# Compression weights issued by GpSimd in a DMA queue of their own, in a layer on eight cores

### What is the reference?

```python
def nsa_compress(tok, pe, w1, w2):
    S = tok.shape[1]
    n_cmp = (S - CMP_LEN) // CMP_STRIDE + 1
    idx = jnp.arange(n_cmp)[:, None] * CMP_STRIDE + jnp.arange(CMP_LEN)[None, :]
    blocks = tok[:, idx] + pe[None, None, :, None, :]
    h = jax.nn.gelu(jnp.einsum('bnlhd,ldf->bnhf', blocks, w1))
    return jnp.einsum('bnhf,fd->bnhd', h, w2)
...
    kc = nsa_compress(k_c, pe_cmp_k, w_cmp_k1, w_cmp_k2)
    vc = nsa_compress(kv[:, :, 1], pe_cmp_v, w_cmp_v1, w_cmp_v2)
```

### What does the change do?

GpSimd issues the two `w2` loads and all eight compression pieces, in one step `cmp_load` after `cmp_blocks`. It waits for the slots as SyncE did. Each of the ten transfers has a semaphore of its own, so the slots' counts leave these pieces out, and TensorE waits for each on its own semaphore. SyncE skips them.

```diff
-LOADS = {"x0": 0, "x1": 1, "rope": 2, "mask": 10, "alpha": 51, "w2": 72, "mem": 39}
+LOADS = {"x0": 0, "x1": 1, "rope": 2, "mask": 10, "alpha": 51, "mem": 39}
...
-        rope_tables past_table level_table causal_table cmp_blocks.1 cmp_blocks.0 level_k level_q
+        rope_tables past_table level_table causal_table cmp_blocks.1 cmp_blocks.0 cmp_load level_k level_q
...
         slot[tick] = a
+        if job in ("cmp0", "cmp1"):
+            continue
         arrivals[a] += 16
...
-        alpha_in, w2_in = (sem(n) for n in ("alpha_in", "w2_in"))
+        alpha_in = sem("alpha_in")
+        w2_in = [sem(f"w2_in{kind}") for kind in range(2)]
+        cmp_in = {(f"cmp{kind}", s): sem(f"cmp{kind}_in{s}") for kind in range(2) for s in range(4)}
...
                 job, s = TICKS[tick]
-                if job == "mv":
+                if job in ("mv", "cmp0", "cmp1"):
                     return
...
-                if job.startswith("cmp"):
-                    w1 = (io["w_cmp_k1"], io["w_cmp_v1"])[int(job[3])]
-                    src = w1[0].rearrange("(c l) d f -> (l d) c f", l=2)[:, 4 * s:4 * s + 4, :]
-                    sp.dma_start(dst.rearrange("p (c f) -> p c f", c=4), src).then_inc(arrived, 16)
-                    return
...
-                if job != "mv":
+                if job in ("cmp0", "cmp1"):
+                    pe.wait_ge(cmp_in[(job, s)], 16)
+                elif job != "mv":
                     pe.wait_ge(raw_in[slot_of[tick]], slot_value[tick])
...
-                pe.wait_ge(w2_in, 16 * 2)
+                pe.wait_ge(w2_in[0], 16)
...
+            def cmp_load():
+
+                for kind, name in enumerate(("w_cmp_k2", "w_cmp_v2")):
+                    pool.dma_start(w2[:, kind, :, :], io[name][0].rearrange("(b f) d -> f b d", f=P)
+                                   ).then_inc(w2_in[kind], 16)
+                for tick in range(NTICK):
+                    job, s = TICKS[tick]
+                    if not job.startswith("cmp"):
+                        continue
+                    dst = raw_piece(tick)[:, 0:2 * NCOL].rearrange("p (c f) -> p c f", c=4)
+                    if slot_after[tick] >= 0:
+                        pool.wait_ge(piece_done.sem, piece_done.of(slot_after[tick]))
+                    w1 = (io["w_cmp_k1"], io["w_cmp_v1"])[int(job[3])]
+                    src = w1[0].rearrange("(c l) d f -> (l d) c f", l=2)[:, 4 * s:4 * s + 4, :]
+                    pool.dma_start(dst, src).then_inc(cmp_in[(job, s)], 16)
```

More of the change, by code:

```diff
@@ L577, in mask_load @@
                 sp.dma_start(masks[:, :], io["masks"]).then_inc(mask_in, 16)
-            def w2_load():
-                for kind, name in enumerate(("w_cmp_k2", "w_cmp_v2")):
-                    sp.dma_start(w2[:, kind, :, :], io[name][0].rearrange("(b f) d -> f b d", f=P)).then_inc(w2_in, 16)
             def alpha_load():
@@ L592, in _ @@
             loads = {"x0": lambda: x_load(0), "x1": lambda: x_load(1), "rope": rope_load, "mask": mask_load,
-                     "w2": w2_load, "alpha": alpha_load, "mem": mem_load}
+                     "alpha": alpha_load, "mem": mem_load}
             sp.dma_start(xot[:, :, :], io["x_own"]).then_inc(xot_in, 16)
@@ L832, in vc @@
                 pe.wait_ge(cmp_gelu_done.sem, cmp_gelu_done.of(1))
-                pe.wait_ge(w2_in, 16 * 2)
+                pe.wait_ge(w2_in[1], 16)
                 ring_free("vc")
@@ L1697, in rope_tables @@
                 ins.then_inc(rope_tables_done.sem, 1)
-            steps = {g.__name__: g for g in (past_table, level_table, causal_table, rope_tables, cmp_blocks, level_k,
+            steps = {g.__name__: g for g in (past_table, level_table, causal_table, rope_tables, cmp_blocks, cmp_load, level_k,
                                              level_q)}
```

### Where does the old version spend its time?

One profiled execution on the slowest core, in us unless ns is written; L12 is line 12 of the kernel. 1 busy time (PEld: TensorE's weight loads), 2 busy tenths in 40 slices (PEclk: granted clock), 3 DMA queues, 4 the chain that ended last, 5 costly groups with the idle time before them and its releaser, 6 DMA issues.

```text
span 261.6 us, 4537 instructions; the slowest of 8 cores (256.8 to 261.6 us)
## 1 busy us (share of the span) xinstructions
PE 224.1 (86%) x1882; PEld 133.5 (51%) x1882; DVE 60.2 (23%) x130; ACT 57.9 (22%) x137; POOL 32.7 (13%) x82
## 2 busy tenths in 40 slices
PE   5699999994689999869999999994799989787664
PEld 2264476751134444545877667941667666364310
DVE  1350070050031000734525244360000001033100
ACT  3550150111015000625337633010010001500000
POOL 7405489300000000000000060000000000000000
PEclk9979999997559999999999999799599999999967
DMA  5999999999999999999899999999999999999970
GB/s 143 257 302 326 323 316 328 333 327 329 314 340 318 327 334 331 319 333 311 280 242 306 328 311 322 329 346 334 348 339 311 331 343 347 345 334 317 331 273 28
DMA packets 26892, 80.81 MB, mean 309 GB/s; under 512 B 3472, under 2 KB 7912, under 8 KB 26873
## 3 DMA queue, kind: packets, MB, share of 16 engines
q1 hardware_dynamic: 26873, 80.54, 95.2%
HBM read 80.39 MB, written 0.13 MB: 308 GB/s over the span
## 4 chain that ended last, share of the span: by engine, by line
PE 51%; DMA 40%; ACT 3%; DVE 2%; SPq 2%; issue 1%; ACTq 0%; DVEq 0%
DMA raw<-in_w_mem_kv 15%; DMA raw<-in_w_in 12%; PE ps L703 12%; PE ps L708 8%; PE ps L672 7%; DMA raw<-in_w_out 6%; PE ps L692 6%; PE ps L698 6%; DMA raw<-in_w_branch 4%; PE ps L625 3%; DMA loga<-in_nsa_k_norm 3%; PE ps L881 2%; PE ps L984 1%; PE ps L904 1%; ACT share_d L1015 1%
## 5 line engine op out<-in xcount | busy, mean ns | idle before, releaser
L672 PE MATMUL ps<-raw,xo 128*32 128x256 f32 x512 | 38.9, 412 | 15.5 <-DMA raw<-in_w_in 15.3
L708 PE MATMUL ps<-xt,raw 128*128 128x256 f32 x128 | 31.7, 404 | 2.7 <-DMA raw<-in_w_mem_kv 2.7
L703 PE MATMUL ps<-raw,xt 128*128 128x512 f32 x64 | 30.9, 645 | 0.8 <-DMA raw<-in_w_in 0.8
L708 PEld LDWEIGHTS ps<-xt,raw 128*128 128x128 f32 x128 | 25.1, 201 | 10.0 <-issue 6.5
L672 PEld LDWEIGHTS ps<-raw,xo 128*32 128x32 f32 x512 | 12.7, 112 | 33.1 <-DMA raw<-in_w_in 22.0
L703 PEld LDWEIGHTS ps<-raw,xt 128*128 128x128 f32 x64 | 13.1, 208 | 17.6 <-issue 17.6
L692 PE MATMUL ps<-xt,raw 128*128 128x256 f32 x64 | 16.0, 392 | 0.0
L1638 POOL TENSOR_TENSOR share_d<-kgo,gexp 128x640 f32<-128x640 f32 x1 | 1.7, 1685 | 104.0 <-ACT gexp L1015 104.0
L698 PE MATMUL ps<-raw,xt 128*128 128x512 f32 x32 | 14.6, 616 | 0.0
L1289 DVE TENSOR_REDUCE ssk<-squares 128x4 f32<-128x256 f32 (+1 forms) x5 | 2.6, 523 | 48.8 <-ACT vs L1060 20.3
L692 PEld LDWEIGHTS ps<-xt,raw 128*128 128x128 f32 x64 | 11.5, 189 | 2.8 <-issue 1.6
(11 more groups left out here) (256 smaller groups left out, 272.7 us busy)
## 6 DMA issues: line engine op xcount, KB each, us to landing
raw<-in_w_in SPq DMA_DIRECT2D x76, 512.0 KB, 19.1
raw<-in_w_branch SPq DMA_DIRECT2D x24, 512.0 KB, 13.6
raw<-in_w_mem_kv SPq DMA_DIRECT2D x8, 1024.0 KB, 20.5
raw<-in_w_in SPq DMA_DIRECT2D x8, 536.0 KB, 18.3
raw<-in_w_in SPq DMA_DIRECT2D x8, 520.0 KB, 16.6
raw<-in_w_out SPq DMA_DIRECT2D x8, 512.0 KB, 14.9
raw<-in_w_cmp_v SPq DMA_DIRECT2D x4, 512.0 KB, 15.5
raw<-in_w_cmp_k SPq DMA_DIRECT2D x4, 512.0 KB, 8.6
```

The source lines that it names most:

```text
L672: ins = pe.matmul(bank[j * TO:(j + 1) * TO, 0:OC], st, w[:, c + j * OC:c + (j + 1) * OC], start=first, stop=last, skip_group_check=True)
L703: ins = pe.matmul(tall_bank(6 * t + b), xt[:, s, t * P:(t + 1) * P], w[:, b * NCOL:(b + 1) * NCOL], start=first, stop=last)
L708: ins = pe.matmul(o, w[:, m * P:(m + 1) * P], xt[:, s, :], start=first and m % 2 == 0, stop=last, skip_group_check=True)
```

### How long did it take before?

| what | value |
| --- | --- |
| device time, median of 3 | 264.63 us |
| the profiled execution's own time | 263.62 us |
| its span, slowest core (all cores) | 261.6 us (256.8 to 261.6) |
| TensorE busy | 224.1 us, 86% |
| VectorE, ScalarE, GpSimd busy | 60.2, 57.9, 32.7 us |
| DMA moved | 80.81 MB, mean 309 GB/s |
| SyncE's queue, share of 16 DMA engines' span | 95.2% |

### What happened to the run time?

The kernel now needs 1.3% more time.

| kernel | device time, median | ratio to the kernel before, 95% interval |
| --- | --- | --- |
| before | 264.67 us (263.67 to 267.08) | |
| changed | 269.03 us (268.33 to 273.17) | 1.013 (1.0082 to 1.0178) |

The medians are of 7 runs each, and the ratio is +3.4 us on 264.67. It compares runs in which the cores of neither die were slowed for a reason outside the kernel, so it is not the quotient of the two medians; the profiled execution of the changed kernel was slowed on one die, so rows of it are read on the other. On another chip, where the kernel before takes 269.02 us, the changed kernel took 273.85, a ratio of 1.0166 (1.0112 to 1.0219).

A forecast was written before the change was run, and what follows sets the result against it. The weight stream was taken to bound the kernel around 112 to 140 us, DMA engines being nearly full elsewhere too. From 264.6 us, 1.0 us of idle and 0.3 us of low rate came off, giving 263.3 us, range 260.3 to 267.0.

The forecast's parts named there:

- The stream bounds the kernel, only DMA time lost or gained moves it.: Around 112 to 140 us the weight stream was taken as the bound, with DMA share about 1.0 and PE working 2.10 of 4.00 us.
- Pieces of many small packets hold SyncE back.: Compression pieces were said to fill SyncE's queue and hold back what is behind them; two take it 6.78 us.
- The 8.6 us to landing: Landing time of pieces issued after the compression pieces, against the usual 19.1, taken as a sign of little standing in the queue.
- The idle 1.0 us around 124 to 132 us goes, and the time with it.: With a separate queue SyncE goes on to the next pieces, removing 0.44 + 0.56 us of idle: 264.6 to 263.6 us.
- The two shares, 0.89 and 0.86: DMA shares in two 4 us stretches right after the nearly full one, read as 1.0 us of idle.
- Interleaved queues win back 0.3 us of the low rate.: Mixing small and large packets was to improve compression pieces' 244 GB/s, against 330, gaining 0.3 us and reaching 263.3.
- Both queues share the engines, three pieces come 5 us later, half of that reaches the end: 267 us.: Strongest slower case: from 112 us PE's awaited pieces come at half rate, slots free late; slower by over 1% had 0.22.
- GpSimd has nothing else to do, bytes, slots and order stay.: GpSimd was said to be free before 152 us, with bytes, slots and PE's order unchanged; no time was counted.

### Why was the prediction wrong?

The forecast was 263.3 us, a small gain; measured were 269.03, 1.3% slower. The main cause: the eight compression pieces (4 MB that TensorE takes up only after 145 us) were issued from 106 us on into a queue of their own, and took half of the DMA engines (52.2% against 48.2% from 112 to 136 us) from the pieces `ng` and `gg`, which stand ahead of them in the stream and which TensorE needed first. On core 5 the `gg` pieces landed after 28.2 us instead of 17.3, TensorE was 12.7 us late after them, and the slots it gave back late left the engines idle between 148 and 188 us (share 0.91 instead of 1.01). With the same queue but each issue held back by 9 places of the stream, from 121 us on, the ratio to the kernel before was 0.9994 (0.9965 to 1.0022); that shows the time of issue to be the cause, and not GpSimd or its queue. The links between the time of issue and the end are read from the traces.

Point by point:

- "The stream bounds the kernel, only DMA time lost or gained moves it." Right as far as core 5 shows. It lost 4.9 us, and its engines were idle 3.3 us more and busy 1.6 us more.
- "Pieces of many small packets hold SyncE back." The trace agrees: four of them took SyncE 15.50 us to issue, and GpSimd issued four in 3.00. It was not for want of slots: on core 5 the slot of the second piece was given back at about 105 us, and its issue took 6.98 us from 109.2 on. The reason for it inside the queue was not measured. The 8.6 us to landing that the step leans on are of the keys' pieces, issued last; the values' pieces, two of which took 6.78 us to issue, landed after 15.5 us there.
- "The idle 1.0 us around 124 to 132 us goes, and the time with it." This step failed. The two shares, 0.89 and 0.86, were those of the slowest core, the lowest of the eight; the others showed 0.90 to 1.05 there. Where the holes were filled, nothing came of it: on core 5 the share from 120 to 140 us was 1.00 to 1.03 with the pieces issued late by GpSimd and 0.93 to 1.00 with them left to SyncE, and the kernels took 270.54 and 270.02 us. From 148 to 188 us the first had 0.96 where the second had 1.00: on this core the idle had moved. That this is the reason is read from one core and not shown; over all cores the first had 0.96 to 1.00.
- "Interleaved queues win back 0.3 us of the low rate." Not seen; the engines' busy time on core 5 rose from 248.2 to 249.8 us.
- "Both queues share the engines, three pieces come 5 us later, half of that reaches the end: 267 us." This was given as the way to the other side, and it is what happened; the sum of the forecast put it at nothing. Its waits were sized about right: on core 5 TensorE waited 5.3 us longer, at three pieces (on cores 4, 6 and 7 it was 1.9 to 4.0 us). The term that it lacked is the lower clock. After a stretch in which TensorE worked 1.64 of 4.00 us the granted clock fell to 0.50, where products of 1.13 us took 2.07, some 5.6 us in all on core 5. Of the 12.7 us by which TensorE was late, 4.9 reached the end of that core, less than half. The mistake was the weight: in each run here that began to issue the pieces by 111 us into a second queue, the `gg` pieces landed after 24.7 to 29.9 us on core 5 (17.3 and 18.3 with SyncE issuing all), and the forecast let the likeliest case pass without it.
- "GpSimd has nothing else to do, bytes, slots and order stay." Right for GpSimd and the bytes. But the order of arrival was not kept: one queue had held it.

The Trainium skill, page DMA: Bandwidth & Descriptors, section Queues, rings and completion order, says that a DMA engine takes turns between the queues that have work for it, packet by packet. In the changed kernel the trace agrees: from 112 to 136 us the profile counts 1048 packets of GpSimd's queue beside 1051 of SyncE's, for 52.2% and 48.2%. Where ScalarE issued the pieces it was not one for one in the packets that the profile counts: 1863 of its queue beside 1468 of SyncE's in the same stretch of core 5, for 28.8% and 69.9%. The same page of the Trainium skill, DMA: Bandwidth & Descriptors, section Issuing engines are not separate DMA queues, says that issuing from several engines saves only issue time. The trace agrees there too: 321 GB/s from 104 to 148 us against 324 before.

What stays open: how much of the loss is the lower clock. On core 5, of the 12.7 us, 1.7 were there before the first compression piece was issued, 5.3 are longer waits and the other 5.7 are nearly all work at the lower clock; on the other three cores of its die the longer waits are from 1.9 of 14.4 us to 4.0 of 6.7. That is read and not shown. With 27 products of zeros put into the waits the kernel was 1.7% slower still (a ratio of 1.0336 against 1.0166): they kept the clock at 0.96 to 1.00 on four of the eight cores, but TensorE was at most 0.2 us earlier after the `gg` pieces there, and up to 3.3 us later, as they are work themselves.

### What carries over to other kernels?

One queue was here also an order: with all pieces in it, those needed first came first. Before moving part of a saturated stream to a second queue, count what will be in flight in the first at that moment and halve its rate; then hold back the second queue's issues until the pieces they would overtake have landed, for a slot being free is no reason to fill it. An idle stretch of the DMA engines on one core is a gain only if nothing later takes it back: look at all cores and at the next ring of slots.

### What did the runs show that was not expected?

- The same 4.33 MB of compression weights, with rows of 1 KB, made 1216 packets in GpSimd's queue and 4768 in ScalarE's hardware queue, from the same access pattern.
- An issue of a 512 KB compression piece held GpSimd for 0.75 us, and ScalarE for 27.3 us in six pieces, while its queue was working. Four took SyncE 15.50 us in the kernel before. The packets of GpSimd's pieces ran from about 111 us on, though the first was issued at 106 us.
- Holding each issue back by 4 places of the stream was no better than not at all (1.0186 against 1.013 and 1.0166, on different chips), and by 9 places removed the loss (0.9994).
